# Attention's weights as the stationary operand, the result turned by a DMA transpose

**Trace summary.** How to read it: one execution, slowest core, us unless ns; L and a number is a source line. 1 busy time by engine, 2 the same in 40 slices (tenths; PEclk the granted TensorE clock), 3 DMA queues, 4 the chain that set the end, 5 groups by cost and what they waited for, 6 DMA issues and landing times.

```text
span 2262.4 us, 34496 instructions; the slowest of 8 cores (2215.9 to 2262.4 us)
## 1 busy us (share of the span) xinstructions
PE 2006.7 (89%) x12360; PEld 909.4 (40%) x12360; DVE 1234.6 (55%) x1249; ACT 780.7 (35%) x1285; POOL 656.6 (29%) x427
## 2 busy tenths in 40 slices
PE   4799788898389999999999988998739999999997
PEld 1334333344144444444444443443314344444443
DVE  2355467799356433434444657998915533443455
ACT  3355644466022111111354565655502211111134
POOL 1044456677420000000001546976812000000000
PEclk9899988899599999999999998999867889999999
DMA  9145568798990320322135538999898031232113
GB/s 206 31 71 81 86 113 131 129 158 159 165 238 11 56 45 12 56 35 41 38 113 91 99 55 148 176 168 138 147 209 171 1 56 24 34 56 32 25 38 112
DMA packets 409269, 212.38 MB, mean 94 GB/s; under 512 B 328336, under 2 KB 377616, under 8 KB 409104
## 3 DMA queue, kind: packets, MB, share of 16 engines
q1 hardware_dynamic: 358688, 134.53, 29.6%
q0 software_dynamic: 50416, 75.65, 22.0%
HBM read 182.95 MB, written 23.10 MB: 91 GB/s over the span
## 4 chain that ended last, share of the span: by engine, by line
PE 77%; DMA 7%; issue 4%; DVE 3%; ACT 3%; SPq 3%; POOL 2%; DVEq 0%; ACTq 0%; POOLq 0%
PE psb L610 26%; PE psb L640 14%; PE psb L408 5%; PE psb L505 5%; PE psb L396 4%; PE psb L526 4%; PE psb L592 4%; PE psb L489 3%; PE psb L462 3%; DMA X<-xT 3%; PE psb L512 2%; DMA FB<-FB 2%; SPq L1261 2%; PE psb L535 2%; DVE X L976 2%
## 5 line engine op out<-in xcount | busy, mean ns | idle before, releaser
L976 DVE TENSOR_TENSOR_SCAN X<-X,psb 128x656 f32<-128x656 f32 (+16 forms) x264 | 618.9, 2373 | 154.8 <-ACT X L798 153.3
L610 PE MATMUL psb<-H,MIX 128*128 128x512 bf16 x2816 | 630.7, 385 | 0.0
L1144 POOL TENSOR_TENSOR X<-X 128x272 bf16<-128x272 f32 (+16 forms) x198 | 388.9, 1969 | 315.4 <-DVE X L976 216.2
L610 PEld LDWEIGHTS psb<-H,MIX 128*128 128x128 bf16 x2816 | 277.8, 99 | 339.9 <-issue 41.5
L1018 DVE TENSOR_TENSOR MIX<-FB,psb 128x512 bf16<-128x512 f32 x176 | 120.6, 686 | 438.1 <-PE psb L610 432.1
L853 ACT ACTIVATE FB<-psb 128x512 f32<-128x512 f32 (+2 forms) x182 | 106.3, 585 | 720.1 <-PE psb L610 698.7
L640 PE MATMUL psb<-MIX 128*128 128x512 bf16 (+1 forms) x1584 | 323.6, 361 | 8.7 <-DVE MIX L1018 8.6
L798 ACT ACTIVATE X<-psb 128x800 f32<-128x800 f32 (+10 forms) x356 | 289.5, 835 | 71.1 <-PE psb L462 35.8
L1040 DVE TENSOR_TENSOR X<-X,psb 128x512 f32<-128x512 f32 (+1 forms) x390 | 259.9, 680 | 63.9 <-PE psb L640 62.6
L1174 POOL DMA_DIRECT2D MIX<-w_ffn_in x24 | 21.2, 889 | 700.1 <-PE psb L640 685.6
L640 PEld LDWEIGHTS psb<-MIX 128*128 128x128 bf16 x1584 | 143.9, 99 | 181.0 <-issue 28.9
(11 more groups left out here) (102 smaller groups left out, 1504.0 us busy)
## 6 DMA issues: line engine op xcount, KB each, us to landing
WB<-w_gates POOLq DMA_DIRECT2D x32, 768.0 KB, 7.9
MIX<-w_ffn_in POOLq DMA_DIRECT2D x20, 1024.0 KB, 14.8
X<-xT SPq DMA_DIRECT2D x8, 2048.0 KB, 26.3
MIX<-w_ffn_out POOLq DMA_DIRECT2D x10, 1024.0 KB, 21.5
x_spill<-X SPq DMA_DIRECT2D x4, 2048.0 KB, 8.4
X<-x_spill SPq DMA_DIRECT2D x4, 2048.0 KB, 30.0
MIX<-merged SPq DMA_DIRECT2D x6, 1024.0 KB, 17.4
yT<-FB SPq DMA_DIRECT2D x24, 256.0 KB, 2.9
```

What stands on the lines that cost most here:

```text
L610: ins = e.matmul(PS(b[gu], 0, N), lhsT=MIX[:, o_:o_ + 128], rhs=H(kc, t0, t1), start=kc == 0, stop=kc == 7)
L976: e.tensor_tensor_scan(out=left, data0=left, data1=PS(7, 0, 1, 0, nq).to_broadcast([nq, n]), initial=1.0, op0=ALU.mult, op1=ALU.add).then_ ...
L1144: e.tensor_tensor(out=weights(u, hh, nq)[:, 0:n], in0=stick(u, nq)[:, hh, 0:n], in1=stick(u, nq)[:, hh, 1:n + 1], op=ALU.subtract).then_in ...
```

**Old kernel.**

| what | us |
|---|---|
| time, median of 3 (range) | 2261.15 (2258.99 to 2286.44) |
| profiled execution, span | 2262.4 |
| TensorE matmul busy | 2006.7 (89%) |
| TensorE weight load busy | 909.4 (40%) |
| VectorE / ScalarE / GpSimd busy | 1234.6 / 780.7 / 656.6 |
| value matmuls (L489), busy | 119.1, x2440 |
| chain that ended last | PE 77%, DMA 7%, issue 4%, SyncE's queue 3% |

**Computes.**

```python
def stick_breaking_attention(q, k, v):
    # A[t,s] = beta_ts * prod_{s<j<t} (1 - beta_tj), beta = sigmoid(q.k/sqrt(Dh)), s < t
    ...
        log_stick = lax.cumsum(log_keep, axis=3, reverse=True) - log_keep
        w = jnp.where(mask, jnp.exp(jax.nn.log_sigmoid(z) + log_stick), 0.0)
        outs.append(jnp.einsum('bhqk,bhkd->bhqd', w.astype(v.dtype), vb))
...
def hybrid_layer(...):
    q, k, v, u, gate_pre = split(rms_norm(x, norm1_g) @ w_in)
    a = pool_mixer(u, pool_mix, pool_scale)
    s = stick_breaking_attention(q, k, v)
    merged = g_pool * (a @ w_branch_pool) + g_sb * (s @ w_branch_sb)
    x = x + merged @ w_out
    gt, up = split(rms_norm(x, norm2_g) @ w_ffn_in)
    return x + (silu(gt) * up) @ w_ffn_out
```

**Change tried.** The turned weights become the stationary operand (128 keys x 128 queries) and the values the moving one (64 columns). The result of a unit has its queries on the partitions; ScalarE copies it into a small tile (taken, one of three), and SyncE turns it with one more DMA transpose for each unit into its place in Q0. SyncE does that for unit u-3 ahead of the transposes of unit u, and for the last three units after the first tile of X is loaded back. half_b and last_branch wait for these transposes instead of ScalarE's copies. The loop over heads is now outside the loop over key blocks.

```diff
+        o_turned = [signal("o_turned%d" % s) for s in range(3)]
...
+        def taken(u, kb, nq):
+
+            if kb <= 8:
+                o = u % 3 * 2176 + 2048
+            else:
+                o = 2 * WT_N + W_N + 1536 + u % 3 * 128
+            return FB[0:nq, o:o + 128]
...
                 pe.wait_ge(act_done, ('v', l, kb))
+                bank(4)
                 for hh in range(2):
                     pe.wait_ge(w_turned[u % 2][hh], (l, u, hh))
-                bank(4)
-                for n in range(kb + 1):
-                    kk = kb - n
-                    nk = KB[kk][1] - KB[kk][0]
-                    for hh in range(2):
-                        h = 2 * hp + hh
-                        ins = e.matmul(PS(4, 0, nq, 64 * hh, 64 * hh + 64), lhsT=V(kk, h * 64, h * 64 + 64, nk),
-                                       rhs=wt(u, hh, kb + 1, nq)[0:nk, n, :], start=n == 0, stop=n == kb,
-                                       tile_position=(0, 64 * hh))
+                    c = 64 * hh
+                    h = 2 * hp + hh
+                    for n in range(kb + 1):
+                        kk = kb - n
+                        nk = KB[kk][1] - KB[kk][0]
+                        ins = e.matmul(PS(4, c, c + 64, 0, nq), lhsT=wt(u, hh, kb + 1, nq)[0:nk, n, :],
+                                       rhs=V(kk, h * 64, h * 64 + 64, nk), start=n == 0, stop=n == kb,
+                                       skip_group_check=True)
...
-                pe.wait_ge(act_done, ('o', l, PLANS[l].unit[4 * i, 3]))
+                for u in range(PLANS[l].unit[4 * i, 1], PLANS[l].unit[4 * i, 3] + 1):
+                    pe.wait_ge(o_turned[u % 3], (l, u))
...
-                pe.wait_ge(act_done, ('o', l, len(PLANS[l].units) - 1))
+                for u in range(len(PLANS[l].units) - 3, len(PLANS[l].units)):
+                    pe.wait_ge(o_turned[u % 3], (l, u))
...
                 act.wait_ge(mm_done, ('av', l, u))
-                e.copy(out=mixv(Q0, hp, q0, q1), in_=PS(4, 0, q1 - q0)).then_inc(*act_done.event(('o', l, u)))
+                if u >= 3:
+                    act.wait_ge(o_turned[u % 3], (l, u - 3))
+                e.copy(out=taken(u, kb, nq), in_=PS(4, 0, 128, 0, nq)).then_inc(*act_done.event(('o', l, u)))
...
+                def turn_back(u):
+
+                    kb, hp = units[u]
+                    q0, q1 = KB[kb]
+                    sp.wait_ge(act_done, ('o', l, u))
+                    e.dma_start_transpose(out=mixv(Q0, hp, q0, q1), in_=taken(u, kb, q1 - q0)
+                                          ).then_inc(*o_turned[u % 3].event((l, u), 16))
+
                 for u, (kb, hp) in enumerate(units):
                     nq = KB[kb][1] - KB[kb][0]
+                    if u >= LAG:
+                        turn_back(u - LAG)
...
                     e.dma_start(out=X3[:, :, t0:t1], in_=src).then_inc(*x_in[i].event(('again', l), 16))
+                    if i == 1:
+                        for u in range(len(units) - LAG, len(units)):
+                            turn_back(u)
```

More of the change, by code:

```diff
@@ L783, in att_out @@
                 kb, hp = PLANS[l].units[u]
-                q0, q1 = KB[kb]
+                nq = KB[kb][1] - KB[kb][0]
                 act.wait_ge(mm_done, ('av', l, u))
-                e.copy(out=mixv(Q0, hp, q0, q1), in_=PS(4, 0, q1 - q0)).then_inc(*act_done.event(('o', l, u)))
+                if u >= 3:
+                    act.wait_ge(o_turned[u % 3], (l, u - 3))
+                e.copy(out=taken(u, kb, nq), in_=PS(4, 0, 128, 0, nq)).then_inc(*act_done.event(('o', l, u)))
             def attention(l):
```

**Effect.** Slower: a run takes 2.4% more time than it did.

The kernel became slower: 2317.21 us (median of 4, 2301.84 to 2327.8); against the kernel before the ratio is 1.0236, 95% interval 1.0186 to 1.0286. The forecast of 2270 us (2242 to 2302) was too low. The profiled execution spans 2307.9 us on its slowest core; the median core went from 2238.4 to 2288.2 us.

The account below looks back on a forecast made before the run. The prediction took TensorE to bound most of attention, with transposes, their queue and the load of X on the chain only at its end. Sum: 2261 - 5 (TensorE) + 14 (SyncE's queue, two layers) = 2270 us, range 2242 to 2302.

Parts of the forecast that it names:

- In the filled stretch it mostly fits in time in which the queue waits for GpSimd: SyncE's queue while fill work lasts: the added 1.25 us transpose per unit mostly hides in existing waits.
- +6 us and +1 us for each layer: End of attention: two or three more transposes on the chain, +6; three behind X's first load, +1; +14 for two layers.
- -5 us: TensorE, 2440 new value matmuls: 42 ns each, the middle between 28 and 56, against 44; range -39 to +29 us.
- for most of the attention stage TensorE sets the time: Attention: gate and branch matmuls fill TensorE's gaps, so it bounds until the fill runs out at the end; no size.
- The other side: Strongest contrary case, about 2236 us: load and stream overlap fully, TensorE saves 39 us, small transposes hide in queue idle time.

**Why the prediction was wrong.**

The prediction was 2270 us, 9 us up; the measured ratio of 1.0236 is about 53 us up (0.0236 x 2261). That the kernel would be slower, and by SyncE's queue, was right. How much was not, nor where in the program: the forecast put the cost at the end of each layer's attention, and most of it lay in the first key blocks and where the gate fills begin.

- **The main cause.** The one added DMA transpose for each unit, and the waits on it, cost the time, and the new operand roles cost none that could be measured. With the new matmuls but no such transposes the kernel took 2249.93 us, ratio 0.9992 (0.9957 to 1.0026) to the kernel before; with the old matmuls and the transposes it took 2308.45 us, ratio 1.026, against 1.0236 for the whole change.
- **"In the filled stretch it mostly fits in time in which the queue waits for GpSimd": this step failed.** It was held to be true of all units, and the queue does wait for GpSimd in late ones (38.6 us in 18 waits for one group of its differences, between 400 and 600 us). In the small units of the first key blocks the queue of SyncE was nearly full already: 3.1 to 5.9 us of waits in 50 us, by core, and none of them for GpSimd. Each of these transposes takes it about 1.27 us with the gap, and two for each unit became three. While the first 16 units of layer 0 passed, the queue issued 46 transposes where it had issued 33: 13 x 1.27 = 16.5 us, less the waits 10.6 to 13.4 us, and 12.5 us were measured (50.1 to 62.6 us). In layer 1 there were 14 more on most cores, 17.8 us, and the queue had waited for 9.1 to 11.5 us: 6.3 to 8.7 us, and 8.0 were measured. With a plain copy in its place, 0.53 us of the queue and not 1.15, the loss in layer 0 was 4.5 us. With the transpose issued behind the others and not ahead of them it was 12.7 us: the amount in the queue counts, not the order.
- **A wait that the prediction did not price.** The first gate fills that use the result of key block 8 were released by ScalarE's copy before, and now by a transpose. SyncE issues in order, and the transpose stood behind one whose weights GpSimd had yet to make. TensorE waited up to 6.41 us at a time, and the stretch grew by 11.0 us in layer 0 and 6.5 in layer 1; on core 5, in layer 0, the growth was 6.6 us of idle time and 4.7 us from the same 200 matmuls at a granted clock of 0.71 and not 0.85. With the fills begun four steps later these waits fell from 14.5 to 2.4 us in all and the growth of the stretch was gone, some of it given back later; that the whole time fell with it is not shown (ratio 1.0215 against 1.0236). The prediction named such a wait only for the last three units.
- **The end of attention: +6 us and +1 us for each layer.** From key block 9 to the end of attention the loss is 5.6 us in layer 0 and 8.5 in layer 1. That is near the forecast, but it may be luck: the stretch holds filled units too, and how the loss divides between them and the end wasn't isolated. Without the transposes it is gone (-3.3 and -0.2 us). With copies in their place it is -1.7 and +9.1 us, so in layer 1 the queue's time alone does not explain it; that is left open. For the transposes behind the first load of X TensorE stood 4.3 us in two waits, and the stretch from the end of layer 0's attention through the feed-forward part grew by 2.5 us, of which 1.0 stayed without the transposes; that is about the +1 of the forecast, as far as such small differences tell.
- **TensorE: -5 us was mis-sized, and the term did not count.** The forecast put a value matmul at 42 ns where 44 was read. In the trace the full-height ones follow each other every 29 ns after the change (median of the starts), so load and stream did overlap fully; before, two heads side by side took 56 ns, or 28 each, and the 44 was a share of busy time, which also holds the ends of each group (one matmul is in the trace for 238 ns). So the term should have been near zero for them. What was missed is the block of 16 keys: the starts are 126 ns apart before it and 131 behind it, it now comes twice in each unit, and the value matmuls were busy for 27.9 us more (147.0 against 119.1). The Trainium skill, in "TensorEngine Tiling (Array Packing)", Key Properties, says that changing the tiling mode drains TensorE; if 16 rows after 128 are such a change, which no run here shows, the starts of 126 ns beside 29 agree. Yet with both short matmuls put together TensorE was busy for 29.0 us less and the time stayed (ratio 1.0245), while its waits before these matmuls grew by 29.7 us: the transposes of the weights, not TensorE, let these matmuls start. That "for most of the attention stage TensorE sets the time" was therefore too coarse a step; with TensorE busy for 34.62 of 40 us (87%) in early attention, the queue still set the pace.
- **The other side.** The way to 2236 us asked that TensorE save 39 us, of which it saved nothing, and that the small transposes hide in the queue's idle time; in the early units of layer 0 there were 3.1 to 5.9 us of it for 16.5 us of transposes.

**What to carry to other kernels.**

Before an instruction is added to an in-order queue, read that queue's own timeline in every stage, the one with the smallest work items first: the cost is a fixed time for each item, and where the queue has no waits left it is paid in full. Here 16.5 us of transposes met 3.1 to 5.9 us of waits, and 12.5 us were lost. When a result is to come by a DMA and not by an engine's copy, look at what is queued ahead of that DMA and for what it waits, since the reader now waits for that too. Cutting 29 us of busy time on the busiest engine gave nothing here: take the costs away one at a time before pricing them. And rows of single shapes are not to be added up, since their matmuls overlap: 117.3 and 51.9 us of two shapes were 147.0 us of TensorE.

**What the runs showed of the hardware.**

- A DMA transpose of a single 128x128 bf16 tile held SyncE's queue for 1.21 us in the median and landed 2.5 us after issue; a plain copy of the same tile held it for 0.55 us and landed after 2.2. The Trainium skill, in "DMA: Bandwidth & Descriptors", DMA Transpose (X-bar), says that two streams which transpose at once can corrupt each other, so a second queue for the new transposes is no easy way out; no run here tried one.
- A matmul with 16 rows among those with 128 rows cost far more than one of its neighbours: 126 ns between starts before it and 131 behind it, where its neighbours stand 29 ns apart. Grouping two of them took the busy time of all value matmuls from 147.0 to 118.0 us.
- Matmuls with 128 stationary and 64 moving columns ran at 29 ns each, about the 28 ns (9.8 us for 352) that those with 16 moving columns took: at this size the streaming was hidden.
- In-order issue: the small transpose that TensorE waited for was issued 5.3 us after ScalarE's copy of its tile had ended, since the one ahead of it waited for GpSimd (307.49, 311.37 and 312.77 us on core 5).
